# The recurrence and the output stage of an RWKV-7 layer joined into one block

**Trace summary.** How to read it: one execution, slowest core, us unless ns; L and a number is a source line. 1 busy time by engine, 2 the same in 40 slices (tenths; PEclk the granted TensorE clock), 3 DMA queues, 4 the chain that set the end, 5 groups by cost and what they waited for, 6 DMA issues and landing times. The chain is left out here.

```text
span 1916.8 us, 30404 instructions
## 1 busy us (share of the span) xinstructions
PE 1712.7 (89%) x11692; PEld 977.6 (51%) x11692; DVE 1215.3 (63%) x2238; ACT 551.2 (29%) x1115; POOL 325.4 (17%) x340
## 2 busy tenths in 40 slices
PE   7999899999998998997689999998999767774977
PEld 4644554444445665443356666644445456662432
DVE  2025588898956666765887676659733346562388
ACT  0000472001114331111765555542222234341100
POOL 0101200000120001010013333310033203232120
PEclk9999999999998998998899999999999889897988
DMA  8425503230113315321654444552857576837402
GB/s 287 114 54 139 179 33 122 83 127 34 40 39 92 120 44 178 100 72 36 123 196 125 139 132 127 182 138 52 206 157 198 134 176 175 223 84 226 150 31 82
DMA packets 272767, 237.16 MB, mean 124 GB/s; under 512 B 131317, under 2 KB 228533, under 8 KB 272365
## 3 DMA queue, kind: packets, MB, share of 16 engines
q1 hardware_dynamic: 269364, 226.25, 40.7%
q0 software_dynamic: 3264, 9.02, 1.3%
HBM read 155.21 MB, written 84.53 MB: 125 GB/s over the span
## 5 line engine op out<-in xcount | busy, mean ns | idle before, releaser
L276 PE MATMUL ei_ps<-ev_w,ev_xT 128*128 128x512 f32 x384 | 167.9, 600 | 4.1 <-DMA ev_w<-in_e_w_in 4.1
L669 DVE TENSOR_SCALAR_CACHE_REDUCE ix_flags<-low,ix_cand 128x384 bf16<-128x384 f32 (+1 forms) x186 | 163.7, 942 | 12.2 <-DVE ix_cand L686 12.0
L586 PE MATMUL ix_ps<-ev_w,ev_xT 128*128 128x512 f32 x384 | 165.6, 593 | 0.0
L276 PEld LDWEIGHTS ei_ps<-ev_w,ev_xT 128*128 128x128 f32 x384 | 73.7, 193 | 96.3 <-issue 96.2
L2004 PE MATMUL ri_ps<-od_w,low 128*128 128x512 f32 x256 | 113.0, 601 | 7.3 <-ACT od_big L2208 6.4
L586 PEld LDWEIGHTS ix_ps<-ev_w,ev_xT 128*128 128x128 f32 x384 | 72.7, 190 | 91.0 <-issue 91.0
L1979 PE MATMUL ri_ps<-low,od_w 128*128 128x384 f32 (+1 forms) x384 | 116.8, 457 | 0.2 <-ACT od_big L2125 0.2
L1979 PE MATMUL ri_ps<-ri_xm,od_w 128*128 128x384 f32 (+1 forms) x384 | 115.0, 453 | 0.0
L2004 PE MATMUL ri_ps<-od_w,ri_xm 128*128 128x512 f32 x256 | 113.6, 598 | 0.0
L586 PE MATMUL ix_ps<-low,ev_xT 128*128 128x512 f32 x256 | 110.3, 592 | 0.0
L939 DVE CUSTOM_DVE_ANT_0 at_s<-at_pss,low 128x128 f32<-128x128 f32 (+7 forms) x64 | 48.4, 757 | 72.5 <-PE at_pss L831 71.2
(11 more groups left out here) (378 smaller groups left out, 3098.0 us busy)
## 6 DMA issues: line engine op xcount, KB each, us to landing
ev_w<-in_e_w_in SPq DMA_DIRECT2D x6, 2048.0 KB, 11.2
scratch_h<-ix_qiT SPq DMA_DIRECT2D x40, 256.0 KB
kz<-in_x_prompt SPq DMA_DIRECT2D x16, 512.0 KB, 5.8
od_w<-in_c_w_in SPq DMA_DIRECT2D x16, 512.0 KB
od_w<-in_c_w_in SPq DMA_DIRECT2D x4, 2048.0 KB, 8.7
scratch_h<-ei_stage POOLq DMA_DIRECT2D x24, 256.0 KB, 2.3
ev_w<-scratch_h SPq DMA_DIRECT2D x3, 2048.0 KB, 18.8
go_uvg<-scratch_h SPq DMA_DIRECT2D x8, 768.0 KB
```

Source lines behind the costliest of these rows:

```text
L276: last = nc.tensor.matmul(ps[n % NB][0:rows(t), 0:cw], xT[:, kd, t * P:t * P + rows(t)], rhs, start=(kd == 0), stop=(kd == KD - 1))
L586: last = nc.tensor.matmul(ps[n % NB][:], xT[:, kd, t * P:(t + 1) * P], w_rest[s][:, kd], start=(kd == 0), stop=(kd == KD - 1))
L669: link(nc.vector.tensor_scalar(flags[:, at:at + x.shape[1]], x, s, 0.0, op, ALU.add, accum_out=cnt[:, j:j + 1]), wait=j == NTOP - 1)
```

**Starting point.**

| what | value |
|---|---|
| median of three runs | 1924.76 us |
| profiled execution, its own time | 1918.64 us |
| span of the profiled execution | 1916.8 us |
| TensorE busy | 1712.7 us (89%) |
| VectorE busy | 1215.3 us (63%) |
| ScalarE busy | 551.2 us (29%) |
| GpSimd busy | 325.4 us (17%) |
| mean DMA rate over the span | 124 GB/s |

**Computes.**

```python
def step(S, inp):
    r_t, w_t, k_t, v_t, kk_t, a_t = inp
    sa = jnp.einsum('bhvk,bhk->bhv', S, -kk_t)
    S = S * w_t[:, :, None, :] + sa[..., None] * (kk_t * a_t)[:, :, None, :] + v_t[..., None] * k_t[:, :, None, :]
    return S, jnp.einsum('bhvk,bhk->bhv', S, r_t)

S_fin, out = lax.scan(step, wkv0, (r, w, k, v, kk, a))      # 16 heads x 64
m, var = mean(out), mean((out - m) ** 2)                     # per head
out = (out - m) * lax.rsqrt(var + GN_EPS) * lnx_g + lnx_b
out = (out + sum(r * k * r_k) * v) * jax.nn.silu(g)          # the gate
x = layer_norm(ALPHA * x + out @ w_out, ln_g, ln_b)          # y_prompt, y_sample
```

**Change tried.**

`phase_wkv` and `phase_out` become one block, `phase_wkv_out`, without a barrier between them. The code of the output stage moves into a class `Output` whose parts the engines run behind their part of the recurrence. Its buffers are lent from the recurrence: the output tiles, the scales and small buffers lie in those of the chunk products, the working room of the sample step in those of the gate. The sync queue gets a new order around the last blocks, ScalarE turns tiles 0 and 1 ahead of the last block's square, and each engine waits for what it takes over.

```diff
+        arena = sb("arena", [P, 8 * block4])
+        Gg, Ab, O, sq = blocks(0, 2), blocks(2, 2), blocks(4, 3), blocks(7, 1)[:, 0]
...
+        rows_r, rows_a = rr[:].rearrange("p m a b h t -> p (m a b h t)"), ak[:].rearrange("p m a b t -> p (m a b t)")
+        lent = Lent(rows_r[:, 0:2 * D].rearrange("p (k d) -> p k d", k=2), rows_r[:, 2 * D:3 * D], rows_r[:, 3 * D:4 * D], rows_a[:, 0:D], rows_a[:, D:2 * D], arena,
+                    [b[:, i] for b in ps_i for i in range(2)],
+                    [xu[:].rearrange("p q n -> p (q n)"), os[:].rearrange("p i o b d -> p (i o b d)")])
+        out = Output(nc, g, sh, c, lent)
         block = c.enter_context(nc.Block())
...
+            def load_last():
+                load_g(BLOCKS - 1)
+                sp.wait_ge(z_out[0], 32 * 3)
+                sp.wait_ge(o_mm, QP * (BLOCKS - 2))
+                for t in range(2):
+                    out.load_src(sp, t)
...
                 if m == QUADS:
                     load_wo(0)
+                if m == BLOCKS - 1:
+                    sp.wait_ge(i_mm, SETS * BLOCKS)
+                    load_wo(1)
+                    load_last()
                 if m >= 2:
                     store(m - 2)
-                if m:
+                if m and m < BLOCKS - 1:
                     load_g(m)
-            sp.wait_ge(i_mm, SETS * BLOCKS)
-            load_wo(1)
-            for t in range(3):
-                sp.wait_ge(z_out[t // 2], 32 * 3)
-                sp.wait_ge(o_mm, QP * (BLOCKS - 2))
-                sp.dma_start(sh.tile(t), g["gated"][t * P:(t + 1) * P]).then_inc(src_in, 16)
-            store(BLOCKS - 2)
-            store(BLOCKS - 1)
+            sp.wait_ge(z_out[1], 32 * 3)
+            out.load_src(sp, 2)
+            sp.wait_ge(o_mm, HOPS)
+            out.load_scales(sp)
+            out.load_src(sp, 3)
+            for t in range(NT + 1):
+                out.load_res(sp, t)
+            for m in (BLOCKS - 2, BLOCKS - 1):
+                store(m)
+                sp.wait_ge(z_out[m % 2], 32 * BLOCKS // 2)
+                for t in (2 * m - 8, 2 * m - 7):
+                    out.load_src(sp, t)
+            out.side.load_state(sp)
+            out.side.load_small(sp)
             sp.wait_ge(fin_out, 32 * GROUPS)
             sp.wait_ge(wo_in, 16 * 8)
-            sp.wait_ge(src_in, 16 * 3)
-            for i in range(2):
-                sp.wait_ge(z_out[i], 16 * 2 * BLOCKS // 2)
+            out.finish_sync(sp)
...
         @block.tensor
...
+            def weights_kept(pe):
+                pe.wait_ge(wo_in, 16 * 8)
+                pe.wait_ge(U_d, 2 * HOPS)
+                pe.wait_ge(X_d, 2 * HOPS)
+            def banks_free(pe):
+                pe.wait_ge(O_d, HOPS)
+                pe.wait_ge(S_d, HOPS)
+                pe.wait_ge(fin_d, GROUPS)
+            out.tensor(pe, weights_kept, banks_free)
...
         @block.scalar
...
             root(BLOCKS - 2)
+            for i in range(2):
+                out.keep_turned(act, i)
             act.wait_ge(xc_d, BLOCKS)
             nc.scalar.activation(sq, O[:, (BLOCKS - 1) % 3], ACT.Square).then_inc(sq_d, 1)
             root(BLOCKS - 1)
+            act.wait_ge(z_d, BLOCKS)
+            out.scalar(act, 2)
...
             gate(BLOCKS - 1)
+            out.gpsimd(pool)
...
             for i in range(3):
                 post(BLOCKS - 1, i)
+            out.vector(dve)
...
+class Output:
+    def finish_sync(self, sp):
+        sp.wait_ge(self.turned, self.at["s", 4] + 2)
+        self.side.exchange(sp)
+        total = [0, 0]
+        for t in range(NT + 1):
+            k = t % 2
+            self.side.sync(sp, t)
+            sp.wait_ge(self.y_d, t + 1)
+            dst = g["y_prompt"][t * P:(t + 1) * P] if t < NT else g["y_sample"]
+            sp.dma_start(dst, self.y[0:rows(t), k]).then_inc(self.stored[k], 16)
+            total[k] += 16
...
+    def tensor(self, pe, kept, banks_free):
...
+            pe.wait_ge(self.turned, self.at["x", t] + 2)
+            if t == 0:
+                kept(pe)
+            if t == 1:
+                banks_free(pe)
...
-        phase_wkv(nc, g, m)
-        phase_out(nc, g, m)
+        phase_wkv_out(nc, g, m)
```

More of the change, by code:

```diff
@@ L1379, in _ @@
                     side.own_value(dve)
[L1382 to L1535, removed]
-                dve.wait_ge(sum_mm, 1) if t == NT else dve.wait_ge(mm, t + 1)
-                dve.wait_ge(res_in[t], 16)
-                if t >= 2:
-                    dve.wait_ge(stored[k], total[k])
-                total[k] += 16
-                for hf in range(2):
-                    cs = slice(hf * AW, (hf + 1) * AW)
-                    link(nc.vector.scalar_tensor_tensor(y[0:m, k, cs], res[0:m, t, cs], ALPHA, ps_t[hf][0:m] if t == NT else ps_m[k][0:m, cs], ALU.mult, ALU.add))
-                    link(nc.vector.bn_stats(st[0:m, hf], y[0:m, k, cs]))
-                link(nc.vector.bn_aggr(mv[0:m], st[0:m].rearrange("p a b -> p (a b)")))
-                nc.vector.tensor_scalar(veps[0:m, k:k + 1], mv[0:m, 1:2], LN_EPS, None, ALU.add).then_inc(var_d, 1)
-                dve.wait_ge(rstd_d, t + 1)
-                link(nc.vector.tensor_scalar(y[0:m, k], y[0:m, k], mv[0:m, 0:1], rstd[0:m, k:k + 1], ALU.subtract, ALU.mult))
-                link(nc.vector.tensor_tensor(y[0:m, k], y[0:m, k], gam[0:m], ALU.mult))
-                nc.vector.tensor_tensor(y[0:m, k], y[0:m, k], bet[0:m], ALU.add).then_inc(y_d, 1)
-                dve.wait_ge(y_d, t + 1)
@@ L2411, with phase_wkv_out @@
 AHEAD = 6
-def phase_wkv(nc, g, sh):
+def phase_wkv_out(nc, g, sh):
     with ExitStack() as c:
@@ L2426, in phase_wkv @@
         ak = sb("ak", [P, 2, QP, QP, CL])
-        Gg, Ab = sb("Gg", [P, 2, QP, QP, CL]), sb("Ab", [P, 2, QP, QP, CL])
+        block4 = QP * QP * CL
+        arena = sb("arena", [P, 8 * block4])
+        blocks = lambda at, n: arena[:, at * block4:(at + n) * block4].rearrange("p (n a b t) -> p n a b t", n=n, a=QP, b=QP)
+        Gg, Ab, O, sq = blocks(0, 2), blocks(2, 2), blocks(4, 3), blocks(7, 1)[:, 0]
         X, S = sb("X", [P, 2, 2, CL]), sb("S", [P, 2, QP, CL])
         SP = sb("SP", [P, QP, CL])
-        O, sq, z = sb("O", [P, 3, QP, QP, CL]), sb("sq", [P, QP, QP, CL]), sb("z", [P, 2, QP, QP, CL])
+        z = sb("z", [P, 2, QP, QP, CL])
         stat = sb("stat", [P, 3, 16])
@@ L2434, in phase_wkv @@
         ps_x, ps_u = (xu[:, :, i * P:(i + 1) * P].rearrange("p q (i d) -> p q i d", i=2) for i in range(2))
-        os = [c.enter_context(nc.psum_tensor(f"wk_os{i}", [P, 2, QP, CL], F32)) for i in range(2)]
-        ps_o, ps_s = [b[:, 0] for b in os], [b[:, 1] for b in os]
+        os = c.enter_context(nc.psum_tensor("wk_os", [P, 2, 2, QP, CL], F32))
+        ps_o, ps_s = [os[:, i, 0] for i in range(2)], [os[:, i, 1] for i in range(2)]
         ps_i = [c.enter_context(nc.psum_tensor(f"wk_i{i}", [P, 2, AW], F32)) for i in range(2)]
-        wo_in, src_in = sem("wo_in"), sem("src_in")
+        wo_in = sem("wo_in")
         bk_in = [sem(f"bk_in{i}") for i in range(2)]
@@ L2620, in _ @@
                     over(lambda q, i, h, p: mm(ps_s[1 - st][half(h), p], S[half(h), 1 - st, p], eye[half(h)], True, True)).then_inc(fin_mm, 1)
-                    pe.wait_ge(fin_d, gr + 1)
+                    if gr + 1 < GROUPS:
+                        pe.wait_ge(fin_d, gr + 1)
+            def weights_kept(pe):
[7 more added lines that the diff above has]
+            out.tensor(pe, weights_kept, banks_free)
         @block.scalar
@@ L2652, in _ @@
                         act.wait_ge(var_d, 2 * (n - 1))
-                    nc.scalar.activation(sq[:], O[:, (n - 1) % 3], ACT.Square).then_inc(sq_d, 1)
+                    nc.scalar.activation(sq, O[:, (n - 1) % 3], ACT.Square).then_inc(sq_d, 1)
                 if n >= 2 and k == 0:
@@ L2734, in post @@
                         dve.wait_ge(std_d, n)
-                    step(nc.vector.tensor_reduce(stat[:, 1], flat(sq[:]), AX.X, ALU.add), var_d, 2 * n + 1)
+                    step(nc.vector.tensor_reduce(stat[:, 1], flat(sq), AX.X, ALU.add), var_d, 2 * n + 1)
                     step(nc.vector.tensor_scalar(stat[:, 1], stat[:, 1], 1.0 / CL, GN_EPS, ALU.mult, ALU.add), var_d, 2 * n + 2)
@@ L2784, with __init__ @@
     NPAR = 2 + 4 * DB
-    def __init__(self, nc, g, sh, c, load_src):
+    def __init__(self, nc, g, sh, c, load_src, bufs):
         self.nc, self.g, self.load_src = nc, g, load_src
@@ L2793, in __init__ @@
         self.par = sb("par", [BH, 4, HD])
-        self.S, work = sh.S, sb("work", [BH, 2 * HD * HD])
+        self.S, work = sh.S, bufs.work
         self.prod, self.Sw = (work[:, i * HD * HD:(i + 1) * HD * HD].rearrange("p (v k) -> p v k", v=HD) for i in range(2))
         self.tok = work[0:DB, 0:5 * D].rearrange("p (q d) -> p q d", q=5)
-        self.w, self.b, self.k2, self.t, self.sa, self.o, self.o2 = (sb(n, [BH, HD]) for n in ("w", "b", "k2", "t", "sa", "o", "o2"))
```

(195 more changed lines are left out.)

2 lines of the change are left out of this document (1 added, 1 removed).

**After the run.** The kernel now needs 0.81% less time.

The changed kernel takes 1909.78 us (median of four executions, 1906.72 to 1914.18) against 1925.98 us before (four, 1923.0 to 1928.03): 16.2 us less, a ratio of 0.9919 with a 95% interval of 0.9892 to 0.9946. Measured again later, beside the experiments, the medians were 1909.11 us (four executions) and 1921.41 us (13): 12.3 us less.

What follows compares the result with a forecast made beforehand. The prediction took one thread from TensorE's first turn through the exchange, then VectorE work, to set the end. A turn 15 to 16 us earlier, less some loss, takes 14 us off 1924.76: 1911 us, 8 in 10 between 1904 and 1920.

Steps and rivals of the forecast that it cites:

- The first turn 15 to 16 us earlier: Border before the output stage: tiles 0 and 1, asked for at about 1729, land at 1736 to 1738; TensorE then starts.
- All behind the first turn stays, so the end moves with it: Output stage: work per tile, buffers and order stay, so the end moves by nearly the 15 to 16 us.
- The last gating is put back by some 8 us, off the path: Last block: ScalarE's early turns delay the gating some 8 us, harmless because the sync queue reaches that store late anyhow.
- The sync queue is through just before the exchange wants it: Ahead of the exchange: late stores and 32 small loads done at about 1786, the exchange wanting the queue at about 1788.
- the way to the other side: Sync queue: late landings behind residual loads delay exchange and output tile 0, time about 1930 us; slower given 0.06.
- the 1 to 2 us that the forecast held back for losses: Whole kernel: some gain is lost, so 14 us is taken off for a first turn 15 to 16 us earlier.
- The recurrence is left as it was: Last three hops: the forecast counted no change in their length from the weight load moved there; no size given.

**Why the prediction was right.**

The time was forecast at 1911 us and is 1909.78 us. The mechanism was the one that was named, and one assumption under it was wrong without harm. That the number was met to 1.2 us is in part luck: a gain of 14 us was forecast, and the medians gave 16.2 us in the first measurement and 12.3 us in the second.

**The main cause.** TensorE had stood idle for 26.16 us between the recurrence (32 hops, one behind the other) and the output stage. Tile 0, the first that the output stage turns, was loaded by the sync queue right behind 2 MB of output weight, and its turn then waited until every store of the recurrence had landed. Now the weight is asked for earlier, and the turn starts as soon as tile 0 is there. Counted from hop 28 (the fourth from the last, dated by VectorE's write of its state; the order of work starts to differ there), the first turn comes 22.6 and 22.8 us later in two profiles of the changed kernel, and 39.9 and 39.3 us later in two of the kernel before: 16.9 us gained in the mean, and 15.8 us to the end of the kernel. With the wait for the stores and the old order of the queue put back together (and with them ScalarE's old order; no barrier, the buffers still lent) it was 39.1 us again and the kernel took 1925.41 us, beside 1921.41 us of the kernel before on that chip. So the gain comes from these two, and neither the missing barrier nor the placing of the buffers brought a part of it.

Of the 16.5 us between that kernel and the first profile of the changed one, the wait for the stores accounts for the last 5.6 us: tile 0 was there at 1752.7 and was turned at 1758.34. The order of the queue accounts for 10.9 us: tile 0 was asked for 20.4 us behind hop 28 instead of 15.6 us, and took 13.1 us instead of 7.0 us, with the weight asked for just ahead of it. So by this estimate, to drop the wait and keep the old order would have brought some 6 us; the new order behind the old wait should have brought next to nothing, since the turn would still hang on the last store. No run shows either alone.

The stores' wait and the order of the queue are "the border" in this table; the columns are times in us, the distance from hop 28 to the first turn, and from the first turn to the end:

| profile | hop 28 | first turn | between | to the end |
|---|---|---|---|---|
| before | 1712.89 | 1752.79 | 39.9 | 164.0 |
| before, second | 1719.74 | 1759.01 | 39.3 | 165.2 |
| changed, border put back | 1719.25 | 1758.34 | 39.1 | 165.2 |
| changed | 1723.97 | 1746.57 | 22.6 | 165.5 |
| changed, second | 1720.13 | 1742.94 | 22.8 | 165.8 |
| changed, tiles 0 and 1 ahead of the last gate loads | 1718.95 | 1739.25 | 20.3 | 164.2 |
| changed, weight behind the tiles | 1720.86 | 1743.32 | 22.5 | 175.2 |

**The first turn 15 to 16 us earlier: right.** Counted from hop 28 it is 16.9 us. The forecast had the tiles asked for behind the last gate loads (the operands with which GpSimd gates the last block) and there 7 to 9 us later. In the changed kernel they were asked for at 1739.52 and the one the turn wanted took 7.01 us.

**All behind the first turn stays, so the end moves with it: right.** The last column holds to within 2 us, but for the kernel with the weight behind the tiles; it was about 1 us longer in the two profiles of the changed kernel (165.6 us in the mean) than in the two of before (164.6 us). VectorE still waits 20.1 us (20.0 us before) for output tile 0 to be stored, behind the exchange in which the sample vectors are written to DRAM and read back. Where the turn came 2.4 us earlier still behind hop 28 (tiles 0 and 1 ahead of the last gate loads) the kernel took 1903.11 us.

**The last gating is put back by some 8 us, off the path: right.** ScalarE turns tiles 0 and 1 ahead of it. It ended 30.5 us behind hop 28 before (1743.43) and 36.7 us after (1760.66): 6.2 us later. The end didn't follow it.

**The sync queue is through just before the exchange wants it: right, with more room than feared.** It waited 4.1 us for ScalarE's last copy of the sample vectors; some 2 us had been forecast. So the way to the other side, an exchange put back by late stores and small loads, didn't come about, and of the 1 to 2 us that the forecast held back for losses about 1 us was needed.

**The recurrence is left as it was: wrong, though it cost nothing.** The forecast moved the weight load into the last three hops and took no change of their length into account. They took 17.6 and 18.4 us in the changed kernel, against 12.6 and 14.2 us before. With the load moved out of them they took 14.5 us. It stayed off the path because the first turn hangs on the gating of block 5, which frees the buffers for the last gate loads, and on the loads behind it, not on the last hop. That gating ended 12.9 us behind hop 28 before and 12.8 us after, and TensorE still had 3.23 and 2.63 us to wait for its tile. The load was well placed even so: moved behind the tiles, it held the first projection up by 6.4 us, left half of it to run at a granted clock of 0.50 (10.13 us for 16 matmuls, 7.03 us for the next 16), and the kernel took 1918.54 us.

**Why one pair of profiles misleads.** The two first profiles differ by 4.7 us, the medians by 16.2 us. The recurrence up to hop 28 ended anywhere between 1712.89 and 1723.97 in the seven profiles, and the first pair held the earliest of all and the latest of all. Whether the lent buffers take part in this isn't settled: the kernel with the border put back was 4.0 us slower than the one before (ratio 1.0018, interval 1.0002 to 1.0035), and in its profile none of it lay behind hop 28.

**What to carry to other kernels.**

When a stage ends with its stores landing and the next begins with loads of its own, see which stores the first work of the next stage needs: here tile 0 needed blocks 0 and 4, and its turn had been waiting for block 7. Look at the order of the queue with it: of 16.5 us only some 6 us lay in that wait, and 11 us in the loads ahead of the tile. What an in-order queue puts ahead of the loads that start the next stage is the next wait: tiles 0 and 1 hung on gate loads that they didn't need, and the swap was worth another 6 us by the medians (1909.11 to 1903.11, four executions each, without overlap). To size such a gain from profiles, count from an event just ahead of the changed stretch, and take a second profile of each kernel: the whole spans held 7 us of spread.

**What was not expected of the hardware.**

The recurrence takes 192.9 us in one profile of the kernel before and 199.7 us in another. Hop 23, for one, took 8.0 us in one profile of the changed kernel and 4.8 us in the other. Where this comes from was not looked into.

The granted clock of TensorE was at 0.50, the 1.2 GHz level, through the last hops of the changed kernel, while the engine is listed as busy for 3.56 of 4 us. The Trainium skill (TensorE: Matmul & The Clock Gate, Part 1: The HAM clock gate) says that the chip sets this clock by how busy the array has been of late. The idle stretch of before fits (TensorE without an instruction from 1728 to 1752, the clock at 0.50 from 1732 on); the hops show that a row of small, dependent matmuls can be listed as busy and stay at the lower clock all the same. The stop in hop 29 that is told below came ahead of the fall, as three half-microseconds of the changed kernel show (busy us, then the clock, the DMA share and GB/s):

```profile
1726.50:1727.00 0.50, 0.00 (x0) 0.00 (x0) 0.48 (x2) 0.00 (x0) 0.00 (x0) 1.00 1.11 248
1727.00:1727.50 0.50, 0.34 (x8) 0.21 (x8) 0.50 (x1) 0.05 (x1) 0.00 (x0) 1.00 1.09 225
1727.50:1728.00 0.50, 0.00 (x0) 0.00 (x0) 0.47 (x2) 0.48 (x2) 0.00 (x0) 0.52 1.09 221
```

In all five profiles in which the clock fell in these hops, it fell behind that stop. In the other two (stops of 0.37 and 0.65 us) it stayed at 1.00, though in the second profile of before it fell behind a stop of 0.65 us too. With the queues quiet (the weight behind the tiles, and the second profile of before) it was back at 1.00 ahead of the last hop; in the two profiles of the changed kernel it stayed down to the first turn. Why it stayed down there, these runs don't tell.

TensorE stopped at one and the same place in hop 29, between the eighth and the ninth matmul of one group, for 0.37 to 1.47 us with no wait that the profile shows, in all seven profiles: for 0.92, 1.47 and 1.45 us with the weight load in flight, but also for 1.18 us with the queues quiet. The cause stays open.
